# A decoder layer on eight cores: VectorE's feature work moved to the middle of the groups, B prepared ahead of its direction, tokens turned ahead of the first fill

### Which function is being tuned?

```python
def step(state, inp):
    r_t, w_t, k_t, v_t, a_t, b_t = inp
    sa = jnp.einsum('bhvk,bhk->bhv', state, a_t)
    state = (state * w_t[:, :, None, :] + sa[..., None] * b_t[:, :, None, :]
             + v_t[..., None] * k_t[:, :, None, :])
    return state, jnp.einsum('bhvk,bhk->bhv', state, r_t)
...
decay = jnp.exp(-jnp.exp(w_log))
a_ic = jax.nn.sigmoid((rw_a0[l] + rw_ad @ rw_a2[l]).astype(f32))
kk = heads(kf * rw_k_k[l])
kk = kk / jnp.maximum(jnp.sqrt(jnp.sum(jnp.square(kk), axis=-1, keepdims=True)), 1e-12)
k_h = heads(kf * (1.0 + (a_ic - 1.0) * rw_k_a[l]))
y = _rwkv7_recurrence(r_h, heads(decay), k_h, v_h, -kk, kk * a_h)
```

### What does the change do?

Three things change, all in the order of instructions, and one product is formed in another order.

1. **Features.** `feature_step` of DVE moves most entries: the direction of the first half from slot 17 to 18, of the second from 26 to 27; a low part of weights (L240) from 25 to 22; two of the four decay scans from slots 7 and 8 to 9 and 10; `own_features` from slot 0 to 5 and V's second half from slot 1 to 6; B, A and K accordingly. ACT's table follows in four entries.
2. **B.** A new `rate_and_decay` forms rate times exponential into B (slots 16 and 31), and `make_b` then multiplies by the direction. `decay_b` is gone. The number of operations is the same, and A, no longer B, is now the last of the two and signals `half_ready`.
3. **PE.** The unit of slot 0 moves to slot 1, and `turn_front` moves ahead of `grow16`, except in the third group of a pair, whose `own_maps_of` uses the same PSUM banks.

```diff
-            UNIT_SLOTS = (0, 2, 3, 4, 5, 6, 7, 8)
+            UNIT_SLOTS = (1, 2, 3, 4, 5, 6, 7, 8)
...
+                own = back and n % G == G - 2
                 if back:
                     join16(n)
-                    if n % G == G - 2:
-                        own_maps_of(n // G)
                 fill_slot(0)
+                if own:
+                    own_maps_of(n // G)
+                    fill_slot(1)
+                elif front:
+                    turn_front(ahead)
                 if back:
                     grow16(n)
-                if front:
-                    if back and n % G == G - 2:
-                        pe.wait_ge(own_out, n // G + 1)
+                if own:
+                    pe.wait_ge(own_out, n // G + 1)
                     turn_front(ahead)
                 state_step(n - 1, 0)
-                fill_slot(1)
+                if not own:
+                    fill_slot(1)
...
-                elif slot in (11, 21):
-                    square_keys(i, slot // 21)
-                elif slot in (12, 17):
+                elif slot in (12, 22):
+                    square_keys(i, slot // 22)
+                elif slot in (11, 17):
                     inverse_decay(i, slot // 17)
...
-            def make_b(i, half):
+            def rate_and_decay(i, half):
...
-                dve.wait_ge(dirn_ready, 2 * i + half + 1)
-                chain.link(v.scalar_tensor_tensor(out=B[:, hs], in0=dirn[:, hs], scalar=-1.0, in1=rate[:, hs],
-                                                  op0=ALU.mult, op1=ALU.mult))
+                dve.wait_ge(inverse_ready, 2 * i + half + 1)
+                chain.link(v.tensor_tensor(B[:, hs], rate[:, hs], acc[:, hs], ALU.mult))
+
+            def make_b(i, half):
+                hs = halves(half)
+                v.scalar_tensor_tensor(out=B[:, hs], in0=dirn[:, hs], scalar=-1.0, in1=B[:, hs], op0=ALU.mult, op1=ALU.mult)
...
-                elif slot == 17:
-                    key_direction(i, 0)
+                elif slot in (16, 31):
+                    rate_and_decay(i, slot // 31)
+                elif slot in (18, 27):
+                    key_direction(i, slot // 27)
+                elif slot == 19:
                     make_b(i, 0)
```

More of the change, by code:

```diff
@@ L1425, in feature_step @@
                     scale_prev("K", i, 1)
-                elif slot == 24:
+                elif slot == 21:
                     split.hi(act, at[("K", i + 1) if i + 1 < PAIRS else LATE[0]])
@@ L1592, in make_a @@
                 v.tensor_tensor(chunks(A[:, hs]), chunks(dirn[:, hs]), run[:, half * NC // 2:(half + 1) * NC // 2, 0:CHUNK],
-                                ALU.mult)
-            def decay_b(i, half):
-                hs = halves(half)
-                dve.wait_ge(inverse_ready, 2 * i + half + 1)
-                v.tensor_tensor(B[:, hs], B[:, hs], acc[:, hs], ALU.mult).then_inc(half_ready, 1)
+                                ALU.mult).then_inc(half_ready, 1)
             def rate_factor(i, half):
@@ L1669, in feature_step @@
             def feature_step(i, slot):
-                if slot == 0 and i >= 2:
+                if i >= 2 and slot == (0 if i == PAIRS else 5):
                     own_features(i - 1)
-                elif slot == 1 and i >= 2:
+                if i >= 2 and slot == (1 if i == PAIRS else 6):
                     mix("V", i - 1, 1)
-                elif i == PAIRS:
+                if i == PAIRS and slot < AFTER_LAST:
+                    return
+                if i == PAIRS:
                     late_step(slot - AFTER_LAST)
-                elif slot in (4, 5, 7, 8):
-                    sum_decay(i, (4, 5, 7, 8).index(slot))
-                elif slot in (10, 20):
-                    mix("K", i, slot // 20)
+                elif slot in (4, 5, 9, 10):
+                    sum_decay(i, (4, 5, 9, 10).index(slot))
+                elif slot in (11, 21):
+                    mix("K", i, slot // 21)
                 elif slot == 14:
@@ L1684, in feature_step @@
                     clamp_norm(i, slot // 24)
-                elif slot == 17:
-                    key_direction(i, 0)
+                elif slot in (16, 31):
[3 more added lines that the diff above has]
+                elif slot == 19:
                     make_b(i, 0)
-                elif slot == 18:
+                elif slot == 20:
                     make_a(i, 0)
-                elif slot == 19:
-                    decay_b(i, 0)
-                elif slot == 21:
+                elif slot == 22:
+                    split.lo(dve, at[("K", i + 1) if i + 1 < PAIRS else LATE[0]])
+                elif slot == 23:
                     rate_factor(i, 0)
-                elif slot == 22:
                     rate_key(i, 0)
-                elif slot == 23:
+                elif slot == 28:
                     make_key(i, 0)
-                elif slot == 25:
-                    split.lo(dve, at[("K", i + 1) if i + 1 < PAIRS else LATE[0]])
-                elif slot == 26:
-                    key_direction(i, 1)
-                elif slot == 28:
+                elif slot == 29:
                     mix("V", i, 0)
-                elif slot == 31:
+                elif slot == 32:
                     make_b(i, 1)
-                elif slot == 32:
                     make_a(i, 1)
                 elif slot == 33:
-                    decay_b(i, 1)
-                elif slot == 34:
                     rate_factor(i, 1)
                     rate_key(i, 1)
-                elif slot == 35:
+                elif slot == 34:
                     make_key(i, 1)
-                    if i + 1 == PAIRS:
-                        split.lo(dve, at[LATE[1]])
+                elif slot == 35 and i + 1 == PAIRS:
+                    split.lo(dve, at[LATE[1]])
             def new_state(n, j):
@@ L1803, in _ @@
             key_direction(0, 0)
+            rate_and_decay(0, 0)
             make_b(0, 0)
             make_a(0, 0)
-            decay_b(0, 0)
             mix_receptance(1)
@@ L1812, in _ @@
             key_direction(0, 1)
+            rate_and_decay(0, 1)
             make_b(0, 1)
             make_a(0, 1)
-            decay_b(0, 1)
             split.lo(dve, at["R", 5])
```

### What does the profiler show before the change?

How to read it: one execution, slowest core, us unless ns; L and a number is a source line. 1 busy time by engine, 2 the same in 40 slices (tenths; PEclk the granted TensorE clock), 3 DMA queues, 4 the chain that set the end, 5 groups by cost and what they waited for, 6 DMA issues and landing times. The chain is left out here.

```text
span 1181.4 us, 29758 instructions; the slowest of 8 cores (1167.1 to 1181.4 us)
## 1 busy us (share of the span) xinstructions
PE 1041.1 (88%) x11208; PEld 789.2 (67%) x11208; DVE 611.6 (52%) x977; ACT 505.7 (43%) x780; POOL 259.5 (22%) x689
## 2 busy tenths in 40 slices
PE   5999999998698999999999999997775889869995
PEld 4877778787486666666666666665554567657774
DVE  2212455554272545545454545455544467558886
ACT  3211143433544434443434443433443455547774
POOL 1000000000025454544435544443410100000000
PEclk9999999999799899989899999988888799999998
DMA  8611321200343222212112122224556566739992
GB/s 194 167 36 37 76 71 37 72 19 1 74 123 70 42 41 43 40 36 42 35 23 43 38 41 38 41 39 140 146 159 195 200 207 227 262 123 283 308 326 81
DMA packets 147785, 123.34 MB, mean 104 GB/s; under 512 B 71216, under 2 KB 120128, under 8 KB 147648
## 3 DMA queue, kind: packets, MB, share of 16 engines
q1 hardware_dynamic: 142656, 104.22, 31.9%
q10 hardware_dynamic: 2880, 10.49, 3.0%
q0 software_dynamic: 2112, 6.75, 2.4%
HBM read 114.61 MB, written 6.83 MB: 103 GB/s over the span
## 5 line engine op out<-in xcount | busy, mean ns | idle before, releaser
L253 PE MATMUL PS<-x_high,high 128*128 128x512 f32 (+2 forms) x544 | 220.8, 406 | 5.3 <-DVE low L240 5.2
L254 PE MATMUL PS<-x_low,high 128*128 128x512 f32 (+2 forms) x544 | 201.0, 369 | 0.0
L255 PE MATMUL PS<-x_high,low 128*128 128x512 f32 (+2 forms) x544 | 200.7, 369 | 0.0
L240 DVE TENSOR_TENSOR low<-raw,high 128x1024 fp32r<-128x1024 f32 x75 | 92.0, 1227 | 160.5 <-ACT high L234 160.4
L253 PEld LDWEIGHTS PS<-x_high,high 128*128 128x128 f32 x544 | 104.5, 192 | 33.3 <-issue 11.2
L240 DVE TENSOR_TENSOR low<-late_raw,high 128x1024 fp32r<-128x1024 f32 (+1 forms) x91 | 107.7, 1195 | 34.5 <-ACT high L234 31.5
L234 ACT CAST high<-raw 128x1024 fp32r<-128x1024 f32 x75 | 78.9, 1053 | 108.6 <-PE PS L255 51.5
L1856 POOL TENSOR_TENSOR substitution_term<-blocks_inverted,blocks 64x15 f32<-64x15 f32 (+7 forms) x240 | 86.3, 360 | 164.5 <-DMA blocks<-maps_out 132.1
L255 PEld LDWEIGHTS PS<-x_high,low 128*128 128x128 f32 x544 | 105.1, 193 | 17.9
L234 ACT CAST high<-late_raw 128x1024 fp32r<-128x1024 f32 (+1 forms) x91 | 93.3, 1032 | 47.7 <-PE PS L255 47.3
L254 PEld LDWEIGHTS PS<-x_low,high 128*128 128x128 f32 x544 | 105.4, 194 | 10.3 <-issue 0.5
(11 more groups left out here) (290 smaller groups left out, 1930.2 us busy)
## 6 DMA issues: line engine op xcount, KB each, us to landing
raw<-in_w_in SPq DMA_DIRECT2D x55, 512.0 KB, 4.6
late_raw<-in_w_ffn_in SPq DMA_DIRECT2D x31, 512.0 KB, 8.3
late_raw<-in_w_ffn_out SPq DMA_DIRECT2D x16, 512.0 KB, 9.6
late_raw<-in_w_ckv SPq DMA_DIRECT2D x14, 512.0 KB, 7.9
raw<-in_w_in ACTq DMA_DIRECT2D x12, 512.0 KB, 4.2
more_raw<-in_w_ffn_in SPq DMA_DIRECT2D x9, 512.0 KB, 6.4
raw<-in_xT SPq DMA_DIRECT2D x8, 512.0 KB, 8.7
maps_out<-update_maps SPq DMA_DIRECT2D x32, 128.0 KB, 2.6
```

What stands on the lines that cost most here:

```text
L240: self.nc.vector.tensor_tensor(low, self.view(self.raw, n % self.R, shape), high, ALU.subtract).then_inc(self.lo_out, 1)
L253: mm(out, left[0], right[0], start=start, stop=False)
L254: mm(out, left[0], right[1], start=False, stop=False)
L255: return mm(out, left[1], right[0], start=False, stop=stop)
```

### What were the times without the change?

| what | us |
| --- | --- |
| time, median of 3 runs | 1191.92 (1190.73 to 1192.58) |
| time of the profiled execution | 1183.16 |
| its span, slowest core (core 5) | 1181.4 |
| spans of the eight cores | 1167.1 to 1181.4 |
| groups 0 to 27 on core 5 | 375.3 to 832.8 |
| PE busy on core 5, whole span | 1041.1 (88%) |

### What was expected?

PE was taken as the bound, busy 58.3 of 61.8 us a pair. Core 2 became slowest at 1178.9 - 20.2 - 6.0 = 1152.7, so the span falls 28.7: 1191.9 - 28.7 = 1163.2 us, range 1156 to 1175.

### What happened to the run time?

Faster: a run takes 2.3% less time than it did.

On the chip where both kernels were timed, the changed kernel took 1166.4 us (median of 5 runs), the kernel before 1192.1 us (5 runs). The ratio is 0.977, with an interval of 0.976 to 0.979. Forecast were 1163.2 us, with a range of 1156 to 1175.

The account below looks back on a forecast made before the run.

Parts of the forecast that it names:

- the rival that they stay: Clock falls persist in second groups or move elsewhere, so only 20.2 us come: 1171.7 us; chance 0.14.
- The totals in the recurrence: Groups 0 to 27: 20.2 us net on each core, plus clock gains of 11.0 on core 5, 6.0 on core 2.
- The early tokens: PE transposes ahead of `grow16`: `key_map`'s wait for tokens goes, 8.1 us, less 2.1 for third groups.
- The 1.0 us for a thinner cover of `grow16`: With transposes ahead, `grow16` is just covered while `joined` finishes; 0.05 us a group was charged over 20 groups.
- the low end of the range: 1156 us: PE waits under a tenth of a microsecond go too and the end stage falls, some 7 us less.
- There are 2.7 us of room: SP's loop through DRAM needs 26.7 us a round, while the shortened groups give 29.4.
- The rival of the loop: Loop rounds take 30.5 us, `join16` waits and the clock falls as before: 1186.7 us; chance 0.05.
- Then follow at the same distance: After groups 26 and 27, whose savings are lost (0.95 us in group 26), loads and remaining kernel keep their spacing.
- The step of 8.8 us: The profiled execution lay 8.8 us below the median of runs; the same step was assumed after the change.
- The middle of the group: Rival: new feature places delay each group's sum or mask by 0.4 us, 10.4 us return: 1173.6 us; chance 0.12.
- the rival of a slower kernel: DVE's `carry` comes late for `turn_front`; at 3 us delay the time is 1204.8 us; chance 0.03.
- A lock between DVE and POOL: Moved DVE features may contend with POOL in SBUF: 5.3 us at most, with 0.2 us covered per place, leaving nothing.

Follow-up runs that it names:

- Experiment 2: The feature tables of DVE and ACT and the new form of B, with PE's old order, against the kernel before: 1163.4 us, ratio 0.983.
- Experiment 4: The changed kernel with three unread DVE reductions of 640 columns ahead of `joined` in second groups: 1178.4 us, ratio 0.994 to the kernel before.
- experiment 1: PE's new order alone, with the DVE and ACT tables and B of the kernel before: 1176.2 us, ratio 0.993 to the kernel before.
- experiment 5: The changed kernel itself, run again on the second chip: 1169.1 us, ratio 0.980 to the kernel before.
- the exchange: The changed kernel with SP issuing the loop's maps ahead of the 512 KB weight load: 1155.4, 1156.7 and 1157.3 us in three measurements.
- Experiment 8: The kernel before, with SP issuing the loop's maps ahead of the weight load: 1202.9 us, ratio 1.003 to the kernel before.
- experiment 3: The changed kernel with SP issuing the loop's maps ahead of the 512 KB weight load, first chip: 1155.4 us, ratio 0.975 to the kernel before.
- experiment 9: The changed kernel with two late end-stage weight loads issued ahead of the 14th round's scatter: 1161.3 us, ratio 0.974 to the kernel before.

### Why the forecast held, and where it missed

**The place and the mechanism were right.** `grow16` was bound by what DVE did just ahead of `joined`, and with the features elsewhere its wait is gone (13.4 us in the earlier trace rows, no line after). Experiment 2 shows it by itself: 23.3 us in the groups 0 to 26.

**The clock went with the wait.** Forecast was the loss of all falls in second groups, 11.0 us on core 5 and 6.0 on core 2, and the rival that they stay had 0.14. After, 0 of 56 second groups show one. Experiment 4 turns it round: waits of 1.8 to 2.0 us bring lower clocks back in 6 or 7 of seven on each core. Waits of 1.5 to 1.8 us, as in the earlier trace rows, had brought 31 in 56, and those of 1.6 to 2.0 us in experiment 1 brought 34. So the length of the wait does not decide it alone. That the string of small matmuls by itself does not bring the falls is shown: experiment 2 has PE's order of before and no fall, experiment 4 has the order of the changed kernel and 53. The extra work of DVE in experiment 4 is not the cause either, as far as the profiles tell. Over all 13 of them the clock fell 169 times in the groups 0 to 26, each time during a wait of PE of 1.3 us or more or shortly behind its end. 20 first or third groups are among the places, and there PE waited in `join16` for POOL, not for DVE.

What the falls cost can be added up as length times missing share of the clock, in the mean of the cores over the groups 0 to 26: 9.8 us before, 7.9 in experiment 1, 0.2 in experiment 2, 12.2 in experiment 4 and 0.4 after. Of the 30.0 us that the groups became shorter, about 9.4 are thus the clock's.

**The totals in the recurrence.** To the start of group 27 the steps give core 5 a gain of 20.2 + 0.95 + 11.0 = 32.2 us and core 2 one of 27.2. Measured were 32.4 (426.4 to 394.0) and 29.0 (421.2 to 392.2). Two errors of opposite sign are hidden in that.

**The early tokens were mis-sized.** They were put at 8.1 - 2.1 - 1.0 = 5.0 us. Alone they gave 8.3 us (experiment 1), of which 1.9 are the clock's (9.8 to 7.9), and 8.6 to 10.0 on top of the features when the loop is out of the way (399.3 to 390.7, 389.8 and 389.3). The 1.0 us for a thinner cover of `grow16` was not spent: it starts at 1.19 us without an idle mark, as the row at 452.97 shows. For the other 2 to 4 us there was only the low end of the range, which held waits under a tenth of a microsecond that no line of the earlier trace rows has. Part of them is the clock in experiment 1 and the wait of core 6 for POOL in experiment 2; that the rest is such short waits is not shown.

**The loop was the step that failed.** "There are 2.7 us of room" took the round of the kernel before, 26.7 us, as what the loop needs. It is what the loop needs while its maps go out 2.4 to 9.2 us behind a load of 512 KB (core 5). Shorter groups bring the maps sooner, they meet that load, and their transfer takes 5.1 us instead of 3.3; the round needs 26.7 + 1.8 = 28.5. A pair of 58.2 us offers 29.1 a round in the mean, but not in every round. So `join16` waits for POOL for 0 to 5.5 us on the eight cores, 9.2 at most in experiment 5, and two of these waits carry a fall of the clock with them. The rival of the loop had been given 0.05 and a price of all or nothing (1186.7 us). What came is a share of it, on the cores that it happens to meet: core 7, the slowest, has

```profile
PE PS L1090 <- POOL inverse L1875: 3.5, 4, 1.9
```

while core 1 has none and core 3 one of 0.6 us. The cores were to lie closer together. In the groups 0 to 26 they do, 5.5 us apart where they lay 8.0 apart before, and 3.5 with the exchange. The spans do not, since the cores come to group 0 at times 8.7 us apart and take 350.3 to 358.3 us from group 28 to the end, where before they took 345.8 to 349.7.

**Group 27.** Its wait of ACT was to become longer, not shorter. It did, from 8.40 us to 12.13:

```profile
786.26 1.04 ACT L234 CAST high<-raw 128x1024 fp32r<-128x1024 f32 x1 [12.13 <-DMA raw<-in_w_in]
```

SP issues the load at 781.50, behind a round that began at 752.87; the earlier trace rows has the two at 808.44 and 781.76. The distance of the two is 28.6 us where it was 26.7. Group 27 took 33.2 us in the mean against 31.5. "Then follow at the same distance" was therefore off by some 2 us, and by the same cause, the slower transfer of the maps.

**From the span to the time.** The span fell by 18.5 us (1181.4 to 1162.9), the median by 25.7. The step of 8.8 us from the profiled execution to the median, which I had taken over, was 1.7 us this time (1164.71 to 1166.39): such an execution is one draw. That the forecast came within 3.2 us of the median is therefore in part luck: the slowest span was put at 1152.7 us and measured 1162.9, 10.2 more, and the step was put at 8.8 and was 7.1 less. From the start of group 28 to their end the cores took 354.5 us in the mean, where before they had taken 347.6, with a mean granted clock of 0.889 against 0.917. The change moves hardly anything in that stage. In experiment 5, the changed kernel once more, it was 353.6, and in the ten other runs of experiments 347.6 to 351.9. Experiment 8, the kernel before with the exchange and no wait for POOL, had 351.8 us at a clock of 0.883, so a low clock there does not need the loop's delays. So up to 7 us that the recurrence had won did not reach the span, and some 2 to 3 of them are more than the other kernels lose there. Whether the loop's delays lead to that or the executions happened to have it was not tried apart; it is open.

**The others.** The middle of the group is not too full: the direction stands there, `grow16` and `join32` are on time, and only one wait for the sum shows on core 5 (0.3 us). `carry` ends 1.4 us ahead of the first transpose that needs it (450.35 + 0.42 against 452.17), and no wait of `turn_front` (L1029) stands in the list of core 5, so the rival of a slower kernel had no ground.

**A lock between DVE and POOL** was the rule I had weighed. The fourteen directions of core 5 in their new place (duration min/median/max in ns, first and last start):

```profile
L1577 DVE SCALAR_TENSOR_TENSOR key_direction<-key,neg_k_k,sigmoid_decay x14: 741/744/1185, 392.0 to 760.0; 128x512 f32<-128x512 f32 x14
```

The one at 452.72 took 0.74 us, while POOL's product at 452.99 and those around it ran. The Trainium skill ("SBUF — State Buffer", Who interferes with whom) would let one such operation hold the other for its whole length. A median of 0.744 beside a minimum of 0.741 shows no such hold on DVE's side; one of 14 was longer, by 0.44 us. POOL's side does show one. The same product of POOL, first beside that direction and then with no such operation of DVE beside it:

```profile
452.99 0.61 POOL L1855 TENSOR_TENSOR substitution_term<-blocks_inverted,blocks 64x39 f32<-64x39 f32 x1
...
510.08 0.28 POOL L1855 TENSOR_TENSOR substitution_term<-blocks_inverted,blocks 64x39 f32<-64x39 f32 x1
```

The first ended 0.14 us behind the direction (453.60 against 453.46). Spans on POOL are rough, but its other substitution products on core 5 that started during a two-input feature of DVE ended 0.07 to 0.20 us behind it as well. This cost the loop no more than before, as the waits for POOL in experiment 3 show (L835).

### What carries over to other kernels?

Where a small operation links two steps of the bounding engine, look at what its own engine does just ahead of it, and move that behind the link: the same instructions in another place gave three quarters of this gain. A shorter cycle uses up the room of every loop that runs beside it, and can also change what the loop meets: work out again what each of its transfers stands behind, and send a small transfer that someone waits for ahead of the large one that nobody waits for yet. When a wait ends at a load, look for the next load in the same queue before counting the gain (experiment 9 moved 9 us of it to the neighbour).

### What did the runs show of the chip?

- A wait of 1.8 to 2.0 us of PE inside a dense stretch of matmuls was followed by a lower granted clock in 53 of 56 places (6 or 7 in seven on each core, experiment 4), one of 1.6 to 2.0 us in 34 of 56 (experiment 1), and one of 1.5 to 1.8 us in 31 of 56 (kernel before); the same second groups without such a wait show it in none of 56. The price in PE's busy time was 9.6 us for seven falls (100.8 to 110.4), three quarters of what the waits cost themselves.
- The two transfers of maps to DRAM (128 KB each) on a queue that had been given 512 KB of weights 0.7 us before took 5.1 us at the median until they could be read back, and 3.35 us at the median with 4 us or more in between or with the load behind them. By the pages of the profiles, the median from issue to landing was 2.6 us before and 4.1 after.
- A product on POOL of 0.28 us took 0.61 us when it started during a product of DVE with two inputs in SBUF; DVE's own, at a median of 0.744 us and a minimum of 0.741, was not longer for it.
